# A decoder step on eight cores: prompt scores with keys on the partitions, one more slot in the ring of weights, output turns moved

**Profile.** How to read it: one execution, slowest core, us unless ns; L and a number is a source line. 1 busy time by engine, 2 the same in 40 slices (tenths; PEclk the granted TensorE clock), 3 DMA queues, 4 the chain that set the end, 5 groups by cost and what they waited for, 6 DMA issues and landing times.

```text
span 483.0 us, 7707 instructions; the slowest of 8 cores (479.4 to 483.0 us)
## 1 busy us (share of the span) xinstructions
PE 449.3 (93%) x3210; PEld 319.3 (66%) x3210; DVE 270.0 (56%) x472; ACT 173.1 (36%) x283; POOL 36.3 (8%) x53
## 2 busy tenths in 40 slices
PE   0999999999999999999999989999899787999985
PEld 0766789999999999999999944343464334233421
DVE  2244788899896756988978660359745232000001
ACT  3454487644443334444434341223454103101000
POOL 3021000000000000000001310074100000000000
PEclk9999999999999999999999999999999899799999
DMA  7999998999999799799999999999999699999994
GB/s 194 339 337 341 346 342 281 301 345 338 343 306 345 255 302 310 231 331 306 298 239 302 322 341 333 315 341 329 349 344 347 229 322 319 348 342 344 351 339 170
DMA packets 23776, 151.12 MB, mean 313 GB/s; under 512 B 3789, under 2 KB 4334, under 8 KB 7486
## 3 DMA queue, kind: packets, MB, share of 16 engines
q1 hardware_dynamic: 22728, 147.79, 92.7%
q0 software_dynamic: 512, 2.36, 1.6%
q10 hardware_dynamic: 502, 0.49, 0.3%
HBM read 150.33 MB, written 0.42 MB: 312 GB/s over the span
## 4 chain that ended last, share of the span: by engine, by line
PE 75%; DVE 9%; DMA 9%; ACT 4%; issue 2%; ACTq 1%; DVEq 0%
PE PS L1346 15%; PE PS L1347 14%; PE PS L1348 14%; PE PS L1491 13%; DMA ring<-in_ffn_out 6%; PE PS L1371 4%; PE PS L1481 2%; DMA kv<-in_cache_kv,index 2%; PE PS L1714 1%; DVE wL L973 1%; PE PS L1478 1%; PE PS L1623 1%; DVE wL L911 1%; PE PS L1599 1%; PE PS L1660 1%
## 5 line engine op out<-in xcount | busy, mean ns | idle before, releaser
L1346 PE MATMUL PS<-uH,wH 128*128 128x258 f32 x352 | 101.2, 288 | 0.3 <-DVE wL L973 0.2
L1347 PE MATMUL PS<-uL,wH 128*128 128x258 f32 x352 | 99.4, 282 | 0.0
L1348 PE MATMUL PS<-uH,wL 128*128 128x258 f32 x352 | 99.0, 281 | 0.0
L1346 PEld LDWEIGHTS PS<-uH,wH 128*128 128x128 f32 x352 | 66.2, 188 | 5.2 <-issue 4.1
L1347 PEld LDWEIGHTS PS<-uL,wH 128*128 128x128 f32 x352 | 66.7, 189 | 0.0
L1348 PEld LDWEIGHTS PS<-uH,wL 128*128 128x128 f32 x352 | 66.3, 188 | 0.0
L669 ACT ACTIVATE wH<-ring 128x1024 fp32r<-128x1024 f32 x44 | 46.5, 1057 | 42.6 <-PE PS L1348 42.6
L973 DVE TENSOR_TENSOR wL<-ring,wH 128x1024 fp32r<-128x1024 f32 x44 | 54.5, 1239 | 10.7 <-ACT wH L669 10.0
L1491 PE MATMUL PS<-ring,u 128*64 128x512 f32 (+1 forms) x240 | 52.2, 585 | 1.9 <-DVE u L1325 1.9
L1346 PE MATMUL PS<-aH,wH 128*128 128x258 f32 x176 | 50.1, 285 | 0.1
L1348 PE MATMUL PS<-aH,wL 128*128 128x258 f32 x176 | 49.8, 283 | 0.0
(11 more groups left out here) (339 smaller groups left out, 668.8 us busy)
## 6 DMA issues: line engine op xcount, KB each, us to landing
ring<-in_ffn_out SPq DMA_DIRECT2D x15, 1024.0 KB, 12.9
ring<-in_ada SPq DMA_DIRECT2D x13, 1024.0 KB, 13.9
ring<-in_ffn_in SPq DMA_DIRECT2D x13, 1024.0 KB, 11.6
ring_long<-in_ada SPq DMA_DIRECT2D x9, 1024.0 KB, 10.4
ring_long<-in_ffn_in SPq DMA_DIRECT2D x7, 1024.0 KB, 12.2
ring<-in_up SPq DMA_DIRECT2D x7, 1024.0 KB, 14.2
ring<-in_ada_dve SPq DMA_DIRECT2D x6, 1024.0 KB, 9.8
ring<-in_gate SPq DMA_DIRECT2D x6, 1024.0 KB, 13.7
```

The lines of the kernel that those rows point to most:

```text
L1346: mm(dst, a[0], b[0], start=start, stop=False)
L1347: mm(dst, a[0], b[1], start=False, stop=False)
L1348: return mm(dst, a[1], b[0], start=False, stop=stop)
```

**Timings so far.**

| what | us or share |
|---|---|
| TensorE busy | 449.3 us, 93% |
| VectorE busy | 270.0 us, 56% |
| ScalarE busy | 173.1 us, 36% |
| DMA traffic | 151.12 MB, mean 313 GB/s |
| DMA rate, 370 to 380 us | 346 GB/s |
| first turn of the rotary queries starts (L1587) | 346.94 us |
| `co` products of 2 chunks between scores and probabilities (L1491) | 366.07 us, 3.58 long |
| turns of the probabilities start (L1649) | 369.59 us |
| four turns of 128 columns (L1731) | 0.59 us |
| last product with the cache ends (L1670) | 384.08 us |
| second FFN's products start | 411.38 us |
| last loads land | 475.06 us |

**Task.**

```python
h = x + 0.5 * gf1 * _swiglu(_modulate(_rmsnorm(x, g_norm_ffn1), sf1, cf1), w_ffn1_in, w_ffn1_out)
u = _modulate(_rmsnorm(h, g_norm_mix), sm, cm)
q_a, kv_a, k_pe, glu_in, gate_logits = _split_in(u @ w_in)
q = _mla_query(q_a, ...)                      # normed per head, rotary part turned
kv_lat, k_rope = _mla_latent(kv_a, k_pe, ...)
# keys: k = rmsnorm([kv_lat @ w_uk | k_rope]) per head; prompt attention is causal, softmax over keys
s = einsum('bqhd,bkhd->bhqk', qb, k) * scale
p = softmax(where(k_pos <= q_pos, s, -inf));  o = einsum('bhqk,bkhd->bqhd', p, v)
a_out = einsum('bthd,hdo->bto', o, w_attn_out)
b_out = silu(layernorm(dwconv(glu(glu_in)))) @ w_conv_out
merged = sigmoid(g_a) * a_out + sigmoid(g_b) * b_out
h = h + gm * (merged @ w_out)
y = h + 0.5 * gf2 * _swiglu(_modulate(_rmsnorm(h, g_norm_ffn2), sf2, cf2), w_ffn2_in, w_ffn2_out)
```

**Change tried.**

- Prompt scores: the keys now stand on the partitions (two blocks of 128 tokens), the 512 pairs of head and row on the columns. VectorE multiplies by the keys' inverse norms per partition and head while it takes the scores out of PSUM, and eight turns bring the queries back on the partitions, behind the decode scores. The spreading of the norms (`rkb` on ScalarE, products with the identity, a copy) goes, and one multiplication of `Sp`.
- The core's own residual rows are copied (`hown`, GpSimd) into the tile `rinv`, and the memory of `h` becomes one more ring slot, `ring_rows`, from the latent projections on. What used `rinv` later uses a part of `rs`.
- The turns of `gf2` stand ahead of the merge's turns, those of `h2` ahead of the second FFN, with their copies on ScalarE there too.

```diff
+        (hown,) = over(room["rinv"], ("hown", [P, KT, ROWS]))
+        inv = rs[:, 64:64 + ROWS]
...
+        rows_slot = len(ring)
+        ring.append(sb("ring_rows", [P, SLOT], at=room["h"][0]))
+        ring_in += [sem("ring_keys_in"), sem("ring_early_in"), sem("ring_late_in"), *[sem(f"ring_long{e}_in") for e in range(3)],
+                    sem("ring_rows_in")]
...
+        free.append((HALVES + 2, rows_slot, (hown_done, 1)))
...
             pool.wait_ge(*last_left[keys_slot])
+            pool.wait_ge(un_done, 2 * (KT + 1))
+            g.tensor_copy(hown[:, :, :], h[:, :, O0:O0 + ROWS]).then_inc(hown_done, 1)
...
             f(rk[:, NE:NPG, :], rk[:, NE:NPG, :], ACT.Sqrt, bias=epsc[:, :], scale=1.0 / QK).then_inc(rk_root, 1)
-            act.wait_ge(rk_ready, 1)
-            f(rkb[:, :, :], hrs[:, 0:2 * H].unsqueeze(2).to_broadcast([P, 2 * H, OWN]), ACT.Copy).then_inc(rkb_done, 1)
...
             i_.then_inc(qb_sb, 1)
-            act.wait_ge(ysum_done, 1)
-            act.wait_ge(rkx_ps, 1)
-            f(Sp[:, :, :], PS[:, 6:8, :].rearrange("p a (g n) -> p (a g) n", n=SEQ), ACT.Copy).then_inc(rkx_sb, 1)
...
                 f(pairs(mT)[:, :, 2 * e:2 * e + 2], turned(4 + e)[:, :, 2 * e:2 * e + 2], ACT.Copy).then_inc(mT_sb, 1)
+            act.wait_ge(written, 16 * 7)
+            act.wait_ge(rowsT_ps, 1)
+            f(gf2t[:, :], PS[:, 0, :], ACT.Copy).then_inc(rowsT_sb, 1)
             act.wait_ge(wo_ps, 1)
...
             f(rs[:, 0:ROWS], PS[:, 0, 0:ROWS], ACT.Sqrt, bias=epsc[:, :], scale=1.0 / D).then_inc(h2_root, 1)
+            act.wait_ge(rowsT_ps, 2)
+            f(h2t[:, :], PS[:, 5, :], ACT.Copy).then_inc(rowsT_sb, 1)
...
-                if b == 1:
-                    for n, t in enumerate((h2t, gf2t)):
-                        act.wait_ge(rowsT_ps, n + 1)
-                        f(t[:, :], PS[:, 7, :], ACT.Copy).then_inc(rowsT_sb, 1)
...
 
-            dve.wait_ge(rkx_sb, 1)
+            for t in range(2):
+                dve.wait_ge(st_ps, t + 1)
+                v.tensor_tensor(St[:, t, :].rearrange("p (h r) -> p h r", r=OWN), PS[:, 4 * t, :].rearrange("p (h r) -> p h r", r=OWN),
+                                hrs[:, H * t:H * t + H].unsqueeze(2).to_broadcast([P, H, OWN]), ALU.mult).then_inc(st_sb, 1)
             for a in range(2):
                 pair = Sp[:, 2 * a:2 * a + 2, :]
                 dve.wait_ge(sc_ps, a + 1)
-                own.done(v.tensor_tensor(pair, PS[:, 4 * a, :].rearrange("p (g n) -> p g n", n=SEQ), pair, ALU.mult))
-                own.wait()
-                own.done(v.tensor_tensor(pair, pair, corec[:, K_MASK:K_MASK + SEQ].unsqueeze(1).to_broadcast([P, 2, SEQ]), ALU.add))
+                own.done(v.tensor_tensor(pair, PS[:, 4 * a, :].rearrange("p (g n) -> p g n", n=SEQ), corec[:, K_MASK:K_MASK + SEQ].unsqueeze(1).to_broadcast([P, 2, SEQ]), ALU.add))
                 own.wait()
...
@@ -1290,6 +1295,8 @@
                 src = mod[:, KT * GF2 + 4 * s:KT * GF2 + 4 * s + 4, :]
                 own.done(v.tensor_copy(by_tile(gf2)[:, s, :, 0:OWN], src[:, :, 0:1].to_broadcast([P, 4, OWN])))
                 own.done(v.tensor_copy(by_tile(gf2)[:, s, :, OWN:ROWS], src[:, :, 1:2]))
+            own.wait()
+            dve.sem_inc(gf2_done, 1)
...
                 hc = by_tile(h2)[:, :, half, 0:ROWS]
+                dve.wait_ge(hown_done, 1)
                 own.done(v.tensor_tensor(hc, turned((7, 4)[c])[:, :, half, 0:ROWS], pairs(exp3[:, 0, :, :])[:, :, half], ALU.mult))
                 own.wait()
-                v.tensor_tensor(hc, hc, pairs(h[:, :, O0:O0 + ROWS])[:, :, half], ALU.add).then_inc(h2_done, 1)
+                v.tensor_tensor(hc, hc, pairs(hown)[:, :, half], ALU.add).then_inc(h2_done, 1)
...
 
             pe.wait_ge(tok_sq, 3)
-            pe.wait_ge(rkb_done, 1)
-            for g in range(NG):
-                for t in range(2):
-                    c = H * t + GROUP * g
-                    rk_rows = rkb[:, c:c + GROUP, :].rearrange("p h r -> p (h r)")
-                    i_ = mm(PS[:, 6 + g // 2, SEQ * (g % 2) + P * t:SEQ * (g % 2) + P * t + P],
-                            rk_rows, ident, start=True, stop=True)
-            i_.then_inc(rkx_ps, 1)
             strip_chunk("gb", 1, 3, own_rows)
...
-            pe.wait_ge(rkx_sb, 1)
...
 
             pe.wait_ge(qr_sb, 1)
-            for g in range(NG):
-                if g % 2 == 0:
-                    pe.wait_ge(qa_act, g // 2 + 1)
-                    pe.wait_ge(qa_dve, g // 2 + 1)
-                dst = PS[:, (0, 4)[g // 2], SEQ * (g % 2):SEQ * (g % 2) + SEQ]
-                mm(dst, qrT[:, GROUP * g:GROUP * g + GROUP, :].rearrange("p h r -> p (h r)"), krTp[:, :], start=True, stop=False)
+            pe.wait_ge(qa_dve, 1)
+            for t in range(2):
+                mm(PS[:, 4 * t, :], krTp[:, P * t:P * t + P], qrT[:, :, :].rearrange("p h r -> p (h r)"), start=True, stop=False)
+            pe.wait_ge(qa_act, 2)
+            pe.wait_ge(qa_dve, 2)
+            for t in range(2):
                 for k in range(2):
-                    i_ = mm(dst, qabsT[:, k, GROUP * g:GROUP * g + GROUP, 0:OWN], latT[:, k, :], start=False, stop=(k == 1))
-                if g % 2:
-                    i_.then_inc(sc_ps, 1)
+                    i_ = mm(PS[:, 4 * t, :], latT[:, k, P * t:P * t + P], qabsT[:, k, :, :].rearrange("p h r -> p (h r)"),
+                            start=False, stop=(k == 1))
+                i_.then_inc(st_ps, 1)
...
             i_.then_inc(sT_ps, 1)
 
+            pe.wait_ge(st_sb, 2)
+            for g in range(NG):
+                for t in range(2):
+                    c = SEQ * (g % 2) + P * t
+                    i_ = tr(PS[:, 4 * (g // 2), c:c + P], St[:, t, P * g:P * g + P], ident)
+                if g % 2:
+                    i_.then_inc(sc_ps, 1)
...
+            def rows_turned(t, bank):
+                for i in range(4):
+                    i_ = tr(PS[:, bank, P * i:P * i + P], t[:, 2 * i:2 * i + 2, :].rearrange("p s r -> p (s r)"), ident)
+                i_.then_inc(rowsT_ps, 1)
+
...
 
+            pe.wait_ge(gf2_done, 1)
+            rows_turned(gf2, 0)
             for e in range(2):
...
                         i_.then_inc(wo_ps, 1)
             merge_turned(1)
+            pe.wait_ge(rowsT_sb, 1)
             for c in range(2):
                 pe.wait_ge(h2_sum, c + 1)
                 i_ = mm(PS[:, 0, 0:ROWS], ones[:, :], ysum[:, c, :], start=(c == 0), stop=(c == 1))
             i_.then_inc(h2_ps, 1)
 
 
+            rows_turned(h2, 5)
             pe.wait_ge(u2_done, 1)
...
             def hidden_turned(b, w):
                 pe.wait_ge(fa_done, b + 1)
+                if b == 0:
+                    pe.wait_ge(rowsT_sb, 2)
...
                 if b == 2:
                     pe.wait_ge(fa_done, 1)
-                if b == 1:
-                    rows_turned(h2)
                 strips(f"up{b}", 2 + 2 * (b % 2), u2_rows, w)
-                if b == 1:
-                    pe.wait_ge(rowsT_sb, 1)
-                    rows_turned(gf2)
```

More of the change, by code:

```diff
@@ L337, in decoder_layer @@
         (qn,) = over(room["ropet"], ("qn", [P, 8, NOPE]))
-        (rkb,) = over(room["junk"], ("rkb", [P, 2 * H, OWN]))
         (krTp,) = over(room["nsum"], ("krTp", [ROPE, SEQ]))
         (exp3,) = over((room["qtok"][0], room["qtok"][1] + room["kown"][1]), ("exp3", [P, 3, KT, ROWS]))
+        (St,) = over(room["junk"], ("St", [P, 2, 512]))
         pT, sT = over(room["junk"], ("pT", [P, 2, 512]), ("sT", [P, 512]))
@@ L383, in decoder_layer @@
             sem, ["mod_done", "sil_done", "prod_done", "ah_done", "al_done", "res_done"])
-        kT_late = sem("kT_late")
+        kT_late, hown_done, gf2_done = sem("kT_late"), sem("hown_done"), sem("gf2_done")
         kT_ps, kTH_done, kTL_done, kn_ps, nsq_done, nsum_done, kr_sq, krT_ps, krT_sb, rk_sum, rk_root = map(
@@ L392, in decoder_layer @@
             sem, ["k_ps", "k_sb", "q_sb", "tok_ready", "tok_sq", "tok_sum", "tok_root", "rk_ready", "q_done"])
-        sig_done, krp_ps, krp_sb, rkx_ps, rkx_sb, qn_ps, qb_sb, qr_ps, qr_sb, qs_sb = map(
-            sem, ["sig_done", "krp_ps", "krp_sb", "rkx_ps", "rkx_sb", "qn_ps", "qb_sb", "qr_ps", "qr_sb", "qs_sb"])
+        sig_done, krp_ps, krp_sb, st_ps, st_sb, qn_ps, qb_sb, qr_ps, qr_sb, qs_sb = map(
+            sem, ["sig_done", "krp_ps", "krp_sb", "st_ps", "st_sb", "qn_ps", "qb_sb", "qr_ps", "qr_sb", "qs_sb"])
         sc_ps, nmax, exp_done, pn_done, pT_ps, pT_sb, ov_ps, ov_sb, pv_ps, o_sb = map(
             sem, ["sc_ps", "nmax", "exp_done", "pn_done", "pT_ps", "pT_sb", "ov_ps", "ov_sb", "pv_ps", "o_sb"])
-        qa_ps, qa_act, qa_dve, rkb_done, sT_ps, sT_sb, sr_ps, sn_ps, mx_done, gmx_done, sub_done, p_done, lsum_done, den_ps = map(
-            sem, ["qa_ps", "qa_act", "qa_dve", "rkb_done", "sT_ps", "sT_sb", "sr_ps", "sn_ps", "mx_done", "gmx_done", "sub_done",
+        qa_ps, qa_act, qa_dve, sT_ps, sT_sb, sr_ps, sn_ps, mx_done, gmx_done, sub_done, p_done, lsum_done, den_ps = map(
```

(21 more changed lines are left out.)

**After the run.** The edit cost 0.66% of the run time.

The changed kernel took 488.78 us (median of 16 runs, 486.42 at the least) against 485.08 us before in the same comparison: ratio 1.0066, 95% interval 1.0049 to 1.0083, so 0.7% slower. Forecast were 482.5 us, with a range from 480.3 to 485.4.

The account below looks back on a forecast made before the run. The weight stream was taken to bound the kernel, with DMA near full except one hole. 3.0 us of it filled, less 0.5 us for a later decode cache product, moves the end by 2.5 us: likeliest 482.5 us, range 480.3 to 485.4.

Parts of the forecast that it names:

- one more ring slot at 3.0 us: Slot over the residual: one more 1 MB load ahead of the 380 to 388 us wait, filling 3.0 of 4.2 us lost.
- the new scores 0.5 us later: Prompt scores: the probabilities' turns come at about 370.1 us instead of 369.6, so the last decode cache product about 0.5 us later.
- the idle time: Ahead of the rotary turns: with the key norms' broadcast gone, TensorE idles some 3.4 us instead.
- the lower clock as the way to a slower kernel: New idle time lowers TensorE's granted clock: decode cache product 4 us later, end about 486.0 us; slower given 0.07.
- VectorE's last step: Ahead of the rotary turns: they wait for this step's end at 346.6 us, starting at 346.9 already, so 0.3 us gained.
- these products by their durations at full clock: Score products: twelve of 256 columns become six of 512, about 0.93 us each, 6.7 us to 5.6.
- the chain of masking, maximum and exponential: Behind the decode scores: one such chain and eight turns (about 1.0 us) move there, with only 3.6 us of co products as cover.
- a microsecond of TensorE's alone is not worth a microsecond: At the end TensorE still waits 4.0 us for ffn2_out chunks, so time taken from it alone does not fully count.

**Why the prediction was wrong.**

The prediction took the weight stream as the bound, priced one more ring slot at 3.0 us of a hole in the DMA, found the new scores 0.5 us later, and so expected the end 2.5 us earlier. The kernel became 0.7% slower instead (ratio 1.0066, interval 1.0049 to 1.0083).

**The main cause is TensorE's clock behind a new wait.** With the products that spread the key norms gone, TensorE reaches the turns of the rotary queries early and waits 1.2 to 2.6 us for VectorE. In the profiled execution its granted clock then fell to half on six of eight cores behind that wait and on a seventh later, among the scores, for 3 to 24 us, where the kernel before kept the full clock on all eight in that stretch; the slowest core ran 24 us at half clock and reached the second FFN at 419.5 us, where the slowest core of before did at 411.4. Two runs bear it out. With eight unused products of the same shape put into that wait, the ratio went from 1.0066 to 0.9998 (0.9986 to 1.0009). With nothing changed in the kernel before but those eight products moved behind the wait, the clock fell on six cores, and the ratio became 1.0086 (1.0064 to 1.0107); of that the clock is only a part, as 2.0 us of products then stand behind the wait at any clock: from the first rotary turn to the turns of the probabilities the kernel before takes 22.7 us, the two cores of that run with full clock 25.0 us and the other six 26.6 to 27.9 us.

**The step that failed is the idle time, put at nothing in the sum.** The prediction saw that TensorE would idle (some 3.4 us), and named the lower clock as the way to a slower kernel, with the last product with the decode cache 4 us later and the end at 486.0 us; but it left it out of the sum and gave it little chance. Measured were up to 2.6 us of idle time, up to 24 us at half clock behind it, and the end of that product at 392.35 us on the slowest core after, 8.3 us later than on the slowest core before. The trace of before had the example: the clock stood at 0.68 in 380 to 384 us and at 0.57 in 408 to 416 us, each behind waits of VectorE that add up to 2.5 to 3.2 us. The Trainium skill says of this, in "TensorE: Matmul & The Clock Gate", Part 1, that "the default state is throttled, and activity releases the throttle". The trace agrees as far as it goes: the clock fell behind idle time, and at 1.2 GHz a chunk took 3.68 us instead of 1.94.

**A wait was misread as well.** The prediction let the rotary turns wait for VectorE's last step, which ends at 346.6 us, and so start only 0.3 us earlier. They wait for the step ahead of it. VectorE on the core that was read, before (start us, us, instruction):

```profile
345.34 0.41 DVE L1177 TENSOR_REDUCE y<-ctmp 128x8 f32<-128x248 f32 x1
```

and on core 7 after:

```profile
343.76 0.41 DVE L1181 TENSOR_REDUCE y<-ctmp 128x8 f32<-128x248 f32 x1
344.08 0.94 DVE L1121 TENSOR_REDUCE hss<-sig 128x8 f32<-128x768 f32 x1
```

On core 7 the turns start at 344.28 us, 0.1 us behind the first of these steps and while the second still runs. On the core that was read they could so start at 345.9 us, by an estimate from these rows: 1.1 us earlier instead of 0.3, with some 2.7 us of idle time instead of 3.4; the cores with the long wait measured 2.6 us. With that reading the forecast would have been 0.8 us lower still, farther from what was measured.

**A second, smaller drop belongs to the new scores.** In the run with the wait filled, the clock fell on seven cores among the score products, for 3 to 7 us, with no wait right ahead, and made the stretch from the first rotary turn to the probabilities' turns 1.6 to 3.4 us longer than the 23.9 us of the core that kept its clock; in the changed kernel it shows on one core. There two rotary products over 32 partitions and 512 columns now follow one another, where before each of 256 columns was followed by two over all 128 partitions. No run isolates this, and what of the drop is owed to the rotary products stays open. The prediction had priced these products by their durations at full clock, and core 1, whose clock held, took just that long: 5.6 us from the first start to the last end, 5.6 forecast.

**The slot's 3.0 us was a second failed term.** The slot alone, in the kernel before, measured 1.0003 (0.9983 to 1.0022) on one chip and 0.9982 (0.9966 to 0.9999) on another: 0 to 0.9 us, and at most 1.7 by the intervals. It did fill the hole. But the hole was read on one core, and the metric is the slowest of eight. In the trace of before, core 1 lost 4.2 us in its hole and spanned 483.0 us; core 5, in two windows of 4 us (the last three fields are granted clock, DMA share and GB/s)

```profile
380.00:384.00 4.00, 3.53 (x30) 1.60 (x23) 0.21 (x1) 0.38 (x1) 0.00 (x0) 1.00 0.81 309
384.00:388.00 4.00, 3.47 (x74) 2.50 (x73) 1.86 (x10) 0.00 (x0) 0.00 (x0) 1.00 0.92 309
```

lost 4 x 0.19 + 4 x 0.08 = 1.1 us and spanned 482.5 us. Filling core 1's hole alone could not bring the end much below 482.5. And a hole is not all lost to the chip: while one core stands, another loads faster. In the changed kernel, core 6 and then core 7 in the same 12 us:

```profile
388.00:400.00 12.00, 11.25 (x67) 4.87 (x69) 4.18 (x18) 1.25 (x3) 0.00 (x0) 1.00 1.01 418
```

```profile
388.00:400.00 12.00, 9.35 (x125) 5.40 (x126) 4.09 (x20) 1.30 (x3) 0.00 (x0) 1.00 0.49 173
```

The two together had 591 GB/s; where neither stands, from 424 to 460 us, each has about 345. The Trainium skill, "HBM Reference", Specifications (TRN2), says that the two cores of a domain share its bandwidth, some 358 GB/s for each, and that a core streaming alone reaches about 425. The 345 and the 418 GB/s here agree with it; which cores form a pair no run here was made to show.

**What held.** The prediction let the chain of masking, maximum and exponential outlast the co products; on the cores with full clock TensorE waits 0.9 us there. On core 1 the stretch from the first rotary turn to the probabilities' turns became 23.9 us (343.74 to 367.61) instead of 22.7 (346.94 to 369.59), 1.2 us more where 0.8 were forecast: a term of the right kind, somewhat too small. That a microsecond of TensorE's alone is not worth a microsecond held too, the other way round: the slowest core reached the second FFN 8.1 us later and ended only 1.9 us later; 5.2 of the 6.2 us between are the 4.0 us of waits for chunks and the 1.2 us of output turns in the second FFN that the slowest core of before had, both gone. The output turns were not run alone.

**What to carry to other kernels.**

Work of TensorE that nobody waits for can be worth its time: before taking it out, see which wait the next instruction then meets, and whether the clock in the rows falls behind waits of that length; if so, put other useful products there. Look up which instruction raises the semaphore that a wait is for; it need not be the last one that runs ahead of it. On several cores that share the memory, price a hole in one core's DMA by the spans of the cores that do not have it, and look at the spread of the spans as well as at their mean.

**What the runs showed of the hardware that was not expected.**

The new wait ahead of the rotary turns had very different costs: behind 2.6 us of idle time core 3 ran about 10 us, core 5 about 6 us and core 7 24 us at half clock, though core 7's TensorE was busy all that time; behind 1.2 us cores 0, 4 and 6 ran about 3.3 us so, and behind 1.3 us core 1 did not fall at all. On core 7 the clock came back during the products over all 128 partitions and 512 columns. What decides between them was not settled.
